# Row products that end sum by sum, float32r logit masks and column-held gate logits in a two-block transformer kernel

**Profiler page.** The page is one execution under the profiler, slowest core; times in us unless marked ns, Lnnn a source line. Parts: engine busy times, 40 slices in busy tenths (PEclk is TensorE's granted clock), DMA queues, the critical chain, the costliest instruction groups (busy, mean ns, idle before and its releaser), DMA issues.

```text
span 2050.8 us, 34530 instructions
## 1 busy us (share of the span) xinstructions
PE 1938.4 (95%) x14256; PEld 1814.3 (88%) x14256; DVE 1467.6 (72%) x2235; ACT 983.8 (48%) x1563; POOL 235.3 (11%) x182
## 2 busy tenths in 40 slices
PE   6899999999999998999799989998999899999998
PEld 6898999898989997999798879997999798888997
DVE  5655699866477987887677676997676767676555
ACT  5434544563454445555534454435555534455443
POOL 0210111112001110111000001110111000001111
PEclk9999999999999999999899999999999999999999
DMA  5223699432249863655342338983555333253452
GB/s 231 84 102 124 252 341 342 153 115 92 83 166 358 333 253 120 240 242 220 134 144 104 146 127 346 356 335 134 193 184 185 126 142 105 102 185 141 173 188 96
DMA packets 53293, 384.27 MB, mean 187 GB/s; under 512 B 5904, under 2 KB 6032, under 8 KB 6928
## 3 DMA queue, kind: packets, MB, share of 16 engines
q1 hardware_dynamic: 53136, 382.05, 49.6%
HBM read 380.98 MB, written 1.05 MB: 186 GB/s over the span
## 4 chain that ended last, share of the span: by engine, by line
PE 80%; DVE 11%; ACT 4%; issue 3%; DMA 1%; DVEq 0%; SPq 0%; ACTq 0%
PE stream L466 16%; PE stream L467 16%; PE stream L468 16%; PE works L480 5%; PE works L481 5%; PE works L482 5%; DVE w_lo L1156 2%; ACT w_hi L879 2%; DVE mx L1265 2%; PE stream L522 1%; PE stream L523 1%; PE stream L524 1%; PE works L801 1%; DMA raw<-w 1%; DVE x L1245 1%
## 5 line engine op out<-in xcount | busy, mean ns | idle before, releaser
L1156 DVE TENSOR_TENSOR w_lo<-raw,w_hi 128x1024 fp32r<-128x1024 f32 x572 | 737.7, 1307 | 177.8 <-ACT w_hi L879 151.5
L466 PE MATMUL stream<-h_hi,w_hi 128*128 128x256 f32 x2976 | 855.6, 288 | 5.3 <-DVE w_lo L1156 5.1
L467 PE MATMUL stream<-h_lo,w_hi 128*128 128x256 f32 x2976 | 848.2, 285 | 0.0
L468 PE MATMUL stream<-h_hi,w_lo 128*128 128x256 f32 x2976 | 847.6, 285 | 0.0
L879 ACT ACTIVATE w_hi<-raw 128x1024 fp32r<-128x1024 f32 x572 | 591.2, 1051 | 110.9 <-PE works L482 76.5
L466 PEld LDWEIGHTS stream<-h_hi,w_hi 128*128 128x128 f32 x2976 | 577.5, 194 | 12.8 <-issue 9.6
L467 PEld LDWEIGHTS stream<-h_lo,w_hi 128*128 128x128 f32 x2976 | 577.6, 194 | 2.0
L468 PEld LDWEIGHTS stream<-h_hi,w_lo 128*128 128x128 f32 x2976 | 577.1, 194 | 0.0
L1637 POOL TENSOR_TENSOR g_lo<-hid,g_hi 128x256 fp32r<-128x256 f32 x140 | 190.9, 1365 | 1595.5 <-ACT g_hi L909 1595.5
L1059 ACT ACTIVATE gate_t<-stream 128x256 f32<-128x256 f32 x132 | 50.7, 384 | 423.4 <-PE stream L468 420.9
L480 PE MATMUL works<-w_hi,g_hi 128*128 128x512 f32 x528 | 207.1, 392 | 1.2 <-DVE w_lo L1156 1.2
(11 more groups left out here) (407 smaller groups left out, 2162.5 us busy)
## 6 DMA issues: line engine op xcount, KB each, us to landing
raw<-w SPq DMA_DIRECT2D x294, 1024.0 KB, 4.8
mx<-w SPq DMA_DIRECT2D x64, 1024.0 KB, 7.0
par<-p_in SPq DMA_DIRECT2D x2, 1110.0 KB, 7.2
x<-x_in SPq DMA_DIRECT2D x1, 1024.0 KB, 6.9
mx<-bt_in SPq DMA_DIRECT2D x2, 512.0 KB, 5.9
out<-x SPq DMA_DIRECT2D x4, 256.0 KB, 2.4
con<-const_in SPq DMA_DIRECT2D x1, 968.0 KB, 4.8
par<-p_in SPq DMA_DIRECT2D x1, 225.0 KB, 7.0
```

The lines of the kernel that those rows point to most:

```text
L466: mm(o, hi, r_hi[:, kt, :], start=first, stop=False, skip_group_check=True)
L467: mm(o, hi, r_lo[:, kt, :], start=False, stop=False, skip_group_check=True)
L468: last = mm(o, lo, r_hi[:, kt, :], start=False, stop=end, skip_group_check=True)
L1156: v.tensor_tensor(w_lo[:, q % SLOTS, :], raw[:, chunk_of_unit[q] % RAWS, (q % 2) * UNIT:(q % 2 + 1) * UNIT], w_hi[:, q % SLOTS, :].bitcast ...
```

**Timings so far.**

- median of three runs: 2046.43 us (2041.68 to 2052.47)
- profiled execution: 2052.59 us, span 2050.8 us
- busy share of the span: PE 95%, VectorE 72%, ScalarE 48%, GpSimd 11%
- granted TensorE clock, mean: 0.967 of full
- HBM read: 380.98 MB, 186 GB/s over the span
- chain that ended last: PE 80%, VectorE 11%, ScalarE 4%, issue 3%

**Task.**

```python
def hybrid_layer(x, ...):                       # first block, per layer
    h = rms_norm(x, norm1_g)
    proj = h @ w_in                             # q,k,v, z, beta and decay logits, short-conv input
    ...                                         # conv, silu, chunked gated delta rule, short conv
    x = x + jnp.concatenate([o_dn, o_sc], axis=-1) @ w_out
    h2 = rms_norm(x, norm2_g)
    return x + (jax.nn.silu(h2 @ ffn_w_gate) * (h2 @ ffn_w_up)) @ ffn_w_down

def second_block(x, c, ...):                    # per layer
    x = post_add(x, swiglu(pre(x, 0), ...), 0, FFN_RES)
    y = token_mixer(pre(x, 1), ...)             # state-space model + forgetting attention
    x = post_add(x, y, 1, 1.0)                  # x + w * mod * rms_norm(y)
    x = post_add(x, swiglu(pre(x, 2), ...), 2, FFN_RES)

def forgetting_attention(q, k, v, f_logit):     # 8 heads of 64
    cum = jnp.cumsum(jax.nn.log_sigmoid(f_logit), axis=1)
    s = q @ k.T * scale + (cum[q_pos] - cum[k_pos])
    s = jnp.where(k_pos <= q_pos, s, -jnp.inf)
    return softmax(s) @ v
```

**Change tried.** The last two units of a row product run together, sum by sum, through a new function; the last gate/up step of an FFN stands ahead of the last but one row product. Gate logits hold eight weight columns and stream `hf`, into four column groups, whose parts are copied to SBUF and summed with a selection matrix in a step of its own (`gsum`, `fsum`). The cumulative sums of the attention logits are split into two float32r halves, and the mask is float32r. ScalarE makes every second tile of `hf`. `decay` and two `hout` steps move in the step list; three constants get shorter.

```diff
         out.append(("down", j))
         if 2 * j + 3 < FT:
-            out.append(("gu", 2 * j + 3))
+            out.insert(len(out) - (2 * j + 4 == FT), ("gu", 2 * j + 3))
...
-     ("silu", 1), ("pair", 6), ("lead", 2), ("decay", 0), ("pair", 2), ("nsum", 0), ...
+     ("silu", 1), ("pair", 6), ("gsum", 0), ("lead", 2), ("pair", 2), ("decay", 0), ("nsum", 0), ...
...
-    ("pair", 0), ("flog", 0), ("bu", 0), ("pair", 1), ("fwd", 0), ...
+    ("pair", 0), ("flog", 0), ("bu", 0), ("pair", 1), ("fsum", 0), ("fwd", 0), ...
...
-    ("pair", 15), ("norm_p", 6), ("score", 7), ("hout", 1), ("attend", 4), ("turnp", 5),
-    ("glu", 0), ("norm_p", 7), ("attend", 5), ("turnp", 6),
-    ("glu", 1), ("hout", 2), ("attend", 6), ("turnp", 7), ("hsplit", 0),
+    ("hout", 1), ("pair", 15), ("norm_p", 6), ("score", 7), ("attend", 4), ("turnp", 5),
+    ("glu", 0), ("norm_p", 7), ("attend", 5), ("turnp", 6), ("hout", 2),
+    ("glu", 1), ("attend", 6), ("turnp", 7), ("hsplit", 0),
...
+            def product_rows_end(unit, kts, r_hi, r_lo, sums):
+                pe.wait_ge(s_lo_ready, unit + 2)
+                for q in range(2 * TT):
+                    for e, kt in enumerate(kts):
+                        slot = (unit + e) % SLOTS
+                        hi = w_hi[:, slot, (q % 2) * 512:(q % 2) * 512 + 512]
+                        lo = w_lo[:, slot, (q % 2) * 512:(q % 2) * 512 + 512]
+                        a_hi = r_hi[:, kt, (q // 2) * P:(q // 2 + 1) * P]
+                        a_lo = r_lo[:, kt, (q // 2) * P:(q // 2 + 1) * P]
+                        mm(sums[q][:], a_hi, hi, start=False, stop=False)
+                        mm(sums[q][:], a_lo, hi, start=False, stop=False)
+                        last = mm(sums[q][:], a_hi, lo, start=False, stop=e == 1)
+                        if q == 2 * TT - 1:
+                            last.then_inc(s_unit_done, 1)
+                        elif e:
+                            last.then_inc(s_bank_done, 1)
...
-                elif kind == "gates":
-                    pe.wait_ge(s_hf_done, n["h"])
-                    for c in range(TT):
-                        for kt in range(DT):
-                            last = mm(work[0][:, c * 8:c * 8 + 8], hf[:, kt, c * P:(c + 1) * P],
-                                      p1_(L, "w_ba", kt * 8, kt * 8 + 8), start=(kt == 0), stop=(kt == DT - 1))
-                    last.then_inc(s_pe_ba, 1)
+                elif kind in ("gates", "flog"):
+                    pe.wait_ge(s_hhi_done, n["h"])
+                    dst = work[0] if kind == "gates" else turned
+                    for kt in range(DT):
+                        by = p1_(L, "w_ba", kt * 8, kt * 8 + 8) if kind == "gates" else p2_(L, "w_f", kt * 8, kt * 8 + 8)
+                        last = mm(dst[32 * (kt % 4):32 * (kt % 4) + 8, 0:T], by, hf[:, kt, :], start=kt < 4,
+                                  stop=kt >= 4, skip_group_check=True)
+                    last.then_inc(s_pe_part, 1)
+                elif kind in ("gsum", "fsum"):
+                    pe.wait_ge(s_part_sb, 4 * (2 * (B - 1) + L + 1))
+                    dst = work[0] if kind == "gsum" else turned
                     for c in range(TT):
+                        last = mm(dst[:, c * 8:c * 8 + 8], part[:, c * P:(c + 1) * P], c_("sel"), start=True, stop=True)
+                    last.then_inc(s_pe_ba if kind == "gsum" else s_pe_f, 1)
...
-                    mm(o[:, 0:384], ident[:, i:i + 1].to_broadcast([P, P]), cumrows, start=True, stop=False,
-                       skip_group_check=True)
-                    mm(o[:, P:384], ident, c_("pen", P), start=False, stop=False, skip_group_check=True)
+                    pick = ident_r[:, i:i + 1].to_broadcast([P, P])
+                    mm(o[:, 0:384], pick, cum_hi, start=True, stop=False, skip_group_check=True)
+                    mm(o[:, 0:384], pick, cum_lo, start=False, stop=False, skip_group_check=True)
+                    mm(o[:, P:384].rearrange("p (a n) -> p a n", a=2), ident_r[:], pen_r[:].unsqueeze(1).to_broadcast([P, 2, P]),
+                       start=False, stop=False, skip_group_check=True)
...
-                        for t in range(DT):
-                            round_h(n, t)
+                        for made, split in ((0, None), (None, 0), (2, None), (None, 1), (None, 2), (4, None), (None, 3),
+                                            (None, 4), (6, None), (None, 5), (None, 6), (None, 7)):
...
-                    for t in range(DT + 2):
+                    for made, low in ((1, 0), (3, 1), (None, 2), (5, 3), (None, 4), (7, 5), (None, 6), (None, 7)):
...
-PC, NC = columns([("ident", P), ("triu", P), ("ones", P), ("m", 7 * P), ("pen", 3 * P), ("time", T), ("c", 8),
-                  ("final", 8)])
+PC, NC = columns([("ident", P), ("triu", P), ("ones", P), ("m", 7 * P), ("pen", P), ("time", T // 2), ("c", 8),
+                  ("final", 8), ("sel", 8)])
```

More of the change, by code:

```diff
@@ L71 @@
     [("norm", 0), ("pair", 0), ("crow", 0), ("lead", 1), ("silu", 0), ("pair", 1), ("gates", 0), ("lead", 6),
-     ("silu", 1), ("pair", 6), ("lead", 2), ("decay", 0), ("pair", 2), ("nsum", 0), ("lead", 3), ("silu", 2),
+     ("silu", 1), ("pair", 6), ("gsum", 0), ("lead", 2), ("pair", 2), ("decay", 0), ("nsum", 0), ("lead", 3), ("silu", 2),
      ("pair", 3), ("lead", 8), ("silu", 3), ("pair", 8), ("lead", 9), ("nsum", 1), ("pair", 9), ("nroot", 1),
@@ L79 @@
      ("out", 0), ("nsum", 3), ("nroot", 3), ("out", 1), ("nrow", 3), ("out", 2), ("dsplit", 0)]
-    + [("out", k) for k in range(3, DT)] + [("acc", 1), ("norm", 1)]
+    + [("out", k) for k in range(3, DT - 1)] + [("acc", 1), ("norm", 1)]
     + ffn_order()[:8] + [("grow", 0)] + ffn_order()[8:] + [("acc", 0)]
@@ L84 @@
 MIXER = [
-    ("pair", 0), ("flog", 0), ("bu", 0), ("pair", 1), ("fwd", 0), ("pair", 2), ("bu", 1), ("rec", 0),
+    ("pair", 0), ("flog", 0), ("bu", 0), ("pair", 1), ("fsum", 0), ("fwd", 0), ("pair", 2), ("bu", 1), ("rec", 0),
     ("pair", 3), ("back", 0), ("pair", 4), ("y", 0), ("fwd", 1), ("pair", 5), ("bu", 2), ("rec", 1),
@@ L155, in units_of @@
 def units_of(B, kind, i):
-    return 1 if (B, kind) == (1, "pair") and i else UNITS_OF.get(kind, 0)
+    if (B, kind) == (1, "pair") and i:
+        return 1
+    return 2 if (kind, i) == ("out", DT - 2) else UNITS_OF.get(kind, 0)
 NROWS = {1: 0, 0: 1, 2: 2, 3: 3}
@@ L243, in build @@
         mx = sb("mx", [P, MXN])
+        ident_r = sb("ident_r", [P, P], F32R)
+        pen_r = sb("pen_r", [P, P], F32R)
+        cum_r = sb("cum_r", [P, 2, 384], F32R)
         stream = [ps(f"stream{i}", [P, 2, T]) for i in range(2)]
@@ L273, in turned_into, with turned_tile @@
             return work if (B, kind, i) == (1, "norm", 1) else [stat, turned, work[0], work[1]]
+        def turned_tile(into, kt):
+            return into[kt % 4][:, (kt // 4) * T:(kt // 4 + 1) * T]
         def chunk(tensor, q):
@@ L292, in build @@
                                       ("q", "k", "v", "y", "th", "z", "sc"))
+        part = gate_t[:, 0, :]
         dec, lt, qk, xt, xi, lts, tt, kd, vb = (A[k].rearrange("p (n t) -> p n t", t=P) for k in
@@ L326, in build @@
         b0t = Bx["sga"][:, 1024:2048].rearrange("p (e n) -> p e n", e=2)
-        cumrows = p2_(0, "c_im")[:, 0:384]
+        cum_hi, cum_lo = cum_r[:, 0, :], cum_r[:, 1, :]
         pt = p2_(0, "c_re")[:, 0:384]
@@ L356, in build @@
          s_pe_f, s_f_dve, s_f_act, s_lf_done, s_pe_ck, s_cm_done, s_pe_vt, s_vt_sb, s_pe_sc,
-         s_bu_half, s_cum_zero, s_y_out, s_nm_done, s_p_exp, s_p_norm, s_pe_pt, s_pt_sb, s_pe_at, s_pads, s_dt_done) = (
+         s_hfa_done, s_masks_done, s_cl_done, s_bu_half, s_part_zero, s_pe_part, s_part_sb, s_cum_zero, s_y_out, s_nm_done, s_p_exp, s_p_norm, s_pe_pt, s_pt_sb, s_pe_at, s_pads, s_dt_done) = (
             sem(n) for n in """pe_stat sq_done hf_done hhi_done hlo_done gate_th hid_done ghi_done glo_done
@@ L367, in build @@
             tab_sin pe_bu z_sum z_in wv_done s_sum pe_y g_in g_tanh
-            pe_f f_dve f_act lf_done pe_ck cm_done pe_vt vt_sb pe_sc bu_half cum_zero y_out nm_done p_exp p_norm
+            pe_f f_dve f_act lf_done pe_ck cm_done pe_vt vt_sb pe_sc hfa_done masks_done cl_done bu_half part_zero pe_part part_sb cum_zero y_out nm_done p_exp p_norm
             pe_pt pt_sb pe_at pads dt_done""".split())
@@ L539, in _ @@
                             h_hi if kind == "aout" else g_hi, h_lo if kind == "aout" else g_lo)
+                elif kind == "down" and i == FT // 2 - 1:
+                    pe.wait_ge(s_glo_done, n["g"])
+                    product_rows_end(n["split"], [(FT - 2) % 4, (FT - 1) % 4], g_hi, g_lo, after_down)
                 elif kind == "down":
@@ L542, in _ @@
                         row = 2 * i + e
-                        base = n["g"] - min(2 * i + 3, FT)
+                        base = n["g"] - (2 * i + 3 if i < FT // 2 - 2 else FT)
                         pe.wait_ge(s_glo_done, base + row + 1)
@@ L553, in _ @@
```

(103 more changed lines are left out.)

**After the run.** The kernel now needs 1.6% less time.

The changed kernel takes 2012.68 us (median of four runs, 2010.35 to 2015.44) against 2046.02 us for the kernel before beside it: a ratio of 0.9835 with a 95% interval of 0.9805 to 0.9865, so 33 us less. The profiled execution took 2015.44 us, its span is 2013.7 us, 37.1 us shorter than that of the profiled execution before.

The account below looks back on a forecast made before the run. The prediction took TensorE to bound the kernel where the change acts, along with its waits at stage ends. Its gains summed to 36 us, less 3 us for the weight splits, giving 2013 us, range 1997 to 2031.

Parts of the forecast that it names:

- TensorE bounds the kernel: Where the change acts, TensorE is busy for 95% of the span, so every TensorE microsecond removed should count.
- The masks: Score logits of 16 heads: three single-pass products replace f32 held-column and mask products of 12.9 + 9.5 us; gain 10 us.
- The gate logits: Four places: 16.5 us of products go, eight 256-column products and two sums take 1.8 us a place; 8 us counted.
- The row products: Ten stage ends: three of four sums end 1.4 to 4 us earlier, so VectorE works during TensorE's products; gain 13 us.
- The copies of heads: Attention heads: copying them earlier takes away 4 of the 7.2 us that TensorE waits for them.
- The shorter constant load: Load of the constants: making it shorter gives 1 us.
- The 3 us taken off: Row products: 3 us deducted because both last weight units must be split before the last product starts.
- The slower end: Ten row ends and four gate sums each wait 3 us for ScalarE's delayed weight rounding; 2080 us, chance of slower 0.04.

**Why the time was foreseen, and most of its terms were not.**

The forecast of 2013 us met the measured 2012.7 us (from 2046.0 us, ratio 0.9835), but only because terms that missed in both directions cancelled; that it came so close is luck. The main cause of the gain lies in the two token mixers of the second block, which went from 421.6 to 387.9 us: 33.7 of the 37.1 us by which the profiled span fell. TensorE's own products there became shorter, it no longer waits for the copies of heads, and its clock no longer falls: the two mixers had 33.8 us at half clock (a granted clock of 0.50, 1.2 of 2.4 GHz) before (20.5 us from the forget logits on, 6.8 us behind the waits for the copies, 6.5 us in the first projections) and 3.4 us after. At most half of the difference, 15 us, is the clock's share, as an estimate. With the forget logits alone put back the mixers took 14.0 us more, with the places of the copies of heads alone put back 13.4 us more, with the f32 masks alone put back 10.2 us more. The three add up to 37.6 us, more than 33.7: the wait for the copies is longer with the short masks (8.4 us against 7.2 us before), and half clock in the first projections came and went between the runs.

- TensorE bounds the kernel, so that its shorter products count. This held in the second block: putting the f32 masks back cost 10.2 us, where their products took 9.9 us longer from start to next start. It did not hold in the first block, where shorter work became idle time (below).
- The masks were put at a gain of 10 us. This term was right.
- The gate logits were put at 8 us in four places. This step failed, in size and in place. In the second block sixteen products of eight columns took about 4.2 us in a mixer and their successors 1.5 us, which makes 5.4 us over both mixers; but 14.0 us came back with the old form. The other 8.6 us go with the clock. With the old products TensorE's clock stood at 1.00 in the projection ahead of them, fell while they ran, with TensorE busy for 4.00 of 4.00 us, and was at 0.50 in the next 4.1 us, where the same state-space products took 4.1 us instead of 2.4. The forecast priced the products and not what ran behind them.
- On this the Trainium skill, in TensorE: Matmul & The Clock Gate, Part 1 (What's actually happening), says that the clock follows "how busy the PE has been recently" and ties the lower level to idle time. The trace agrees that what ran just before matters, but here the clock fell with TensorE busy for 4.00 of 4.00 us.
- In the first block the new gate logits and sums saved TensorE 3.9 and 5.3 us of busy time in two layers, and the stretches still grew by 2.8 us in all. The decay chain was moved behind one more weight unit, so its work on VectorE and ScalarE came behind the unit's convolution, and TensorE waited up to 7.6 us a layer for the squares behind it, where it had waited 3.0 us. With the decay chain alone put back ahead of the unit these stretches fell by 8.3 us, to 5.6 us less than before the change, and the kernel took 2007.2 us (ratio 0.9781). The forecast took each place as free of waits. The old gate logits of this block were not put back alone.
- The row products were put at 13 us over ten ends. This step failed in part. The ends shrank by 8.1 us (92.7 to 84.6). The transposes behind nine of them did start 11.0 us earlier in all, but the stretch from there to the first projection grew by 4.2 us, since the first norm tile now waits for all four quarters of the transposes; with that tail alone put back the ends took 80.5 us and the kernel 2009.7 us (ratio 0.9792). In the first block the order of the sums gave nothing: with the last two units one after the other, the transposes behind its four ends start just as soon. In the timelines before and after, VectorE adds the last sum ahead of its first step for the norm's root. The wait of 3.00 us at one of these ends did fall by 1.1 us, as forecast, but with either order of the sums; the moved gate/up step is the likely cause and was not tested alone. In the second block the order gave 0.9 to 1.7 us an end.
- The copies of heads were put at 4 of 7.2 us of waits. Too small: all of the wait went, and its return cost 13.4 us, 8.4 us of it waiting, and up to 3.4 us through 6.8 us of half clock behind the waits; the rest goes with half clock in the first projections.
- The shorter constant load was put at 1 us. The first transposes started at 16.9 us instead of 17.0, and the first projection at 22.1 us instead of 21.6.
- The 3 us taken off for the split of both weight units: TensorE waited 1.1 us for it.

So the foreseen terms in the second block were too small by 16 us (10 for the masks, 4 for two of the four gate places, 4 for the copies, against 33.7 us), and most of this was paid by a first block that lost 2.8 us where it was to gain 4 and by ends that gave 5 us less. The slower end that the forecast named, ScalarE's new copies and the norm's halves delaying what follows, exists at a cost of 4 us in the ends, far from the 67 us above 2013 that it would have needed.

**What to carry to other kernels.**

A run of tiny products costs more than its own time when TensorE's clock falls in it: read the granted clock of the stretch behind it before pricing its removal. A short wait can cost part of its length again in the same way: 6.8 us of half clock stood behind two waits of 2.3 us here. When a step moves back in the common order of all engines, ask what work of the other engines it now stands behind: here the same move that gave its input time to arrive put a convolution ahead of it, and turned a saving of 9 us of TensorE's time into a loss of 2.8 us.

**What the runs showed of the hardware.**

Products into four column groups overlap strongly: sixteen records of 379 ns (eight f32 products of 256 columns that hold eight weight columns each) passed in 1.05 us, while an f32 product of 256 columns with 128 held columns took 0.6 us. The Trainium skill, in TensorEngine Tiling (Array Packing), When to Use Tiling, gives fourfold column tiling for a held side of 32 columns. The trace agrees, as two rounds of four products fit into 1.05 us.

One f32 product appears as two records and takes 0.81 us at 384 columns, a float32r one as one record of 0.33 us, and such records followed each other every 0.17 us at the full clock.

The clock can fall while TensorE's records leave no gap: it went from 1.00 to 0.50 during sixteen products of eight columns, with TensorE busy for 4.00 of 4.00 us. It also fell or stayed from run to run in the same work: the six feed-forward stretches took between 1149.3 and 1154.6 us, with 9 to 22 us of them at half clock.
